# Halo tiles that may end behind the first V projection, in an eight-core decoder-layer kernel

### What is the reference?

```python
h = rms_norm(x, norm_gain)                       # tokens x 2048
proj = einsum('bsd,de->bse', h, w_in)            # 16384 columns
q, k, v, z_attn, u_pool, z_pool, gates = split(proj, ...)
q = rms_norm(q); k = rms_norm(k)                 # per head of 128
for g, (window, dilation) in enumerate(((128, 1), (512, 4), (2048, 16))):
    qg = partial_rope(q[:, :, g], pos); kg = partial_rope(k[:, :, g], pos)
    o_g, lse_g = dilated_window_attention(qg, kg, v[:, :, g], window, dilation)
attn = sum_g softmax_g(lse) * o_g
y_attn = (attn * silu(z_attn)) @ w_branch_attn
pool = concat_g((causal_mean(u_g, size_g) - u_g) @ pool_maps[g]) * pool_scale
y_pool = (pool * silu(z_pool)) @ w_branch_pool
merged = sigmoid(g_attn) * y_attn + sigmoid(g_pool) * y_pool
x = x + merged @ w_out
```

### Which lines change?

Tiles of tasks 12 to 23 need not be done before the first V: only tasks 9 to 11 are ended there. The other twelve may go on during the first V (group 1), K and Q, and are ended behind the first head's Q projection (`end_halo`). A tile's step now asks for 2.5 us of slack, by the model, behind its load (0.6 before), and the model's rate for large loads on SyncE's queue is 180 KB per us in place of 270. Steps of tiles 12 to 23 are taken only where ScalarE and VectorE are at most 3.0 us behind TensorE by the model, and 5.0 from the first V on (5.0 throughout before). The attention buffers that are used first (`vSb`, `kS0`, `qS0`, both `rot`) lie behind the halo's buffers; `stat`, `dfix` and `ident` lie in the table's second part. That part is loaded in `end_halo`, the first part where the whole table was loaded. Besides, the last output tile is computed and stored in one piece, not in two of 256 columns.

```diff
-            self.chan[eng] = max(self.chan[eng], at + 1.5) + kb / (270.0 if kb >= 1024 else 540.0)
+            rate = 180.0 if eng == "sp" else 270.0
+            self.chan[eng] = max(self.chan[eng], at + 1.5) + kb / (rate if kb >= 1024 else 540.0)
...
-        at = self.S.ready_at(c.reads, c.writes) + self.MARGIN
+        at = self.S.ready_at(c.reads, c.writes) + c.margin
...
-                    if t.cond.heavy and late <= t.cond.heavy and self.ready(t):
+                    if t.cond.heavy and late <= (self.low if t.cond.low else t.cond.heavy) and self.ready(t):
...
+        stat = zM.put("stat", [128, 3 * 24], F32)
+        dfix = zM.put("dfix", [128, 16], F32)
+        ident = zM.put("ident", [128, 128], BF16)
...
         vS2 = zB.put("vSc", [128, 24, 256], BF16)
-        vS1 = zB.put("vSb", [128, 12, 256], BF16)
...
+        ND_t = [zB.put(f"ND{i}", [128, 2, TOWN], F32) for i in range(2)]
+        zB.at = max(zB.at, R_at + 5 * 4 * D)
+        vS1 = zB.put("vSb", [128, 12, 256], BF16)
         kS[0] = zB.put("kS0", [128, 3072], BF16)
         qS[0] = zB.put("qS0", [128, 1024], BF16)
-        ND_t = [zB.put(f"ND{i}", [128, 2, TOWN], F32) for i in range(2)]
+        rot_t[1] = zB.put("rot1", [64, 1024], BF16)
         rot_t[0] = zB.put("rot0", [64, 1024], BF16)
...
-                yield Cond(reads=[xt.B[loaded[j]]], rings=[xn], heavy=XLATE)
+                yield Cond(reads=[xt.B[loaded[j]]], rings=[xn], heavy=XLATE, margin=2.5, low=j > 11)
...
-                    yield Cond(reads=[xn.B[slot[j]], B_id], rings=[pnd], heavy=XLATE)
+                    yield Cond(reads=[xn.B[slot[j]], B_id], rings=[pnd], heavy=XLATE, margin=2.5, low=j > 11)
...
+        TK.low = 3.0
+        x_tasks = [TK.spawn(x_task(j)) for j in range(9, 24)]
...
-        TK.drain()
+        TK.low = 5.0
+        for t in x_tasks[0:3]:
+            TK.finish(t)
+        TK.drain([t for t in TK.live if t not in x_tasks])
...
-        S.op("pool", lambda g: g.dma_start(out=tab[:], in_=tab_d), writes=[B_tab], dsem="dc5", kb=768)
+        S.op("pool", lambda g: g.dma_start(out=tab[:, 0:T_G[2]], in_=tab_d[:, 0:T_G[2]]), writes=[B_tab], dsem="dc5",
+             kb=336)
...
+        def end_halo():
+            if halo_done[0]:
+                return
+            halo_done[0] = True
+            for t in x_tasks:
+                TK.finish(t)
+            take_over([(f"xt{i}", xt.B[i]) for i in range(3)] + [("xt0", B_x8), ("xn0", xn.B[0]), ("xn1", xn.B[1]),
+                                                                 ("gb", B_gb)])
+            inherit(B_tab2, B_ub + [B_dfix, B_id] + B_st)
+            S.op("pool", lambda g: g.dma_start(out=tab[:, T_G[2]:], in_=tab_d[:, T_G[2]:]), writes=[B_tab2],
+                 dsem="dc6", kb=384)
...
                     ropes += proj_qk("q", g, h, u)
+                    end_halo()
                     attn_of[h] = attention(g, h, u, vi, n == 0, n == 2, ropes)
...
-                parts = [(0, 512)] if (cg, tt_) != (3, 7) else [(0, 256), (256, 256)]
-                for part, (c0, cn) in enumerate(parts):
...
+                for db in range(KC):
+                    mm(P[:], mT[:, db, ts_], wo[cg][:, db, :], db == 0, db == KC - 1, 512, [B_mT[db], B_wo[cg]], [BP])
+                stt(ob_t[oi][:], P[:], 0.5, xr_t[xi][:], ALU.mult, ALU.add, 512, [BP, xr.B[xi]], [ob.B[oi]])
```

More of the change, by code:

```diff
@@ L207, with __init__ @@
 class Cond:
-    __slots__ = ("reads", "writes", "rings", "after", "heavy")
-    def __init__(self, reads=(), writes=(), rings=(), after=(), heavy=0.0):
+    __slots__ = ("reads", "writes", "rings", "after", "heavy", "margin", "low")
+    def __init__(self, reads=(), writes=(), rings=(), after=(), heavy=0.0, margin=0.6, low=False):
         self.heavy = heavy
+        self.low = low
+        self.margin = margin
         self.reads = reads
@@ L225 @@
 class Tasks:
-    MARGIN = 0.6
     def __init__(self, S):
@@ L230, in __init__ @@
         self.live = []
+        self.low = 0.0
     def spawn(self, gen_fn):
@@ L246, in when @@
         c = t.cond
-        at = self.S.ready_at(c.reads, c.writes) + self.MARGIN
+        at = self.S.ready_at(c.reads, c.writes) + c.margin
         for r in c.rings:
             i = r.ctr % r.n
-            at = max(at, self.S.ready_at((), (r.B[i],)) + self.MARGIN)
+            at = max(at, self.S.ready_at((), (r.B[i],)) + 0.6)
         return at
@@ L364, in build_program @@
         mskb = place("mskb", [128, NMSK], BF16)
-        ident = place("ident", [128, 128], BF16)
         tab_at = pos[0]
@@ L370, in build_program @@
         halfb = place("halfb", [128, 32], F32)
-        stat = place("stat", [128, 3 * 24], F32)
-        dfix = place("dfix", [128, 16], F32)
         sq_t = [place(f"sq{i}", [128, 512], BF16) for i in range(2)]
@@ L390, in build_program @@
         uext1 = [zA.put("ub0", [128, UW], F32), zM.put("ub1", [128, UW], F32)]
+        stat = zM.put("stat", [128, 3 * 24], F32)
+        dfix = zM.put("dfix", [128, 16], F32)
+        ident = zM.put("ident", [128, 128], BF16)
         ptr_t = [zA.put(f"pt{i}", [128, TOWN], BF16) for i in range(2)]
         zB = Zone(R_at, R_size)
+        kS, qS, rot_t = [None, None], [None, None], [None, None]
         vS2 = zB.put("vSc", [128, 24, 256], BF16)
-        vS1 = zB.put("vSb", [128, 12, 256], BF16)
-        kS = [None, None]
-        qS = [None, None]
-        rot_t = [None, None]
         kS[1] = zB.put("kS1", [128, 3072], BF16)
         qS[1] = zB.put("qS1", [128, 1024], BF16)
-        rot_t[1] = zB.put("rot1", [64, 1024], BF16)
         E_t = [zB.put(f"E{i}", [128, 512], BF16) for i in range(3)]
+        ND_t = [zB.put(f"ND{i}", [128, 2, TOWN], F32) for i in range(2)]
+        zB.at = max(zB.at, R_at + 5 * 4 * D)
+        vS1 = zB.put("vSb", [128, 12, 256], BF16)
         kS[0] = zB.put("kS0", [128, 3072], BF16)
         qS[0] = zB.put("qS0", [128, 1024], BF16)
-        ND_t = [zB.put(f"ND{i}", [128, 2, TOWN], F32) for i in range(2)]
+        rot_t[1] = zB.put("rot1", [64, 1024], BF16)
         rot_t[0] = zB.put("rot0", [64, 1024], BF16)
@@ L777, in build_program @@
         tile_front[8].done = True
-        for j in range(9, 24):
-            TK.spawn(x_task(j))
+        TK.low = 3.0
+        x_tasks = [TK.spawn(x_task(j)) for j in range(9, 24)]
         u_pool(0)
@@ L796, in build_program @@
             zp_block(2 * gq + 1)
-        TK.drain()
+        TK.low = 5.0
+        for t in x_tasks[0:3]:
+            TK.finish(t)
+        TK.drain([t for t in TK.live if t not in x_tasks])
         SEQ_G = ((1, 2, 0), (2, 1, 0), (1, 2, 0), (2, 1, 0))
         pre_v = (load_wblock(CV + SEQ_G[0][0] * 1024), load_wblock(CV + SEQ_G[0][0] * 1024 + 128))
+        B_tab2 = Buf("tab2")
+        B_tabs = (B_tab, B_tab, B_tab2)
         inherit(B_tab, [B_pm] + B_ub)
-        S.op("pool", lambda g: g.dma_start(out=tab[:], in_=tab_d), writes=[B_tab], dsem="dc5", kb=768)
+        S.op("pool", lambda g: g.dma_start(out=tab[:, 0:T_G[2]], in_=tab_d[:, 0:T_G[2]]), writes=[B_tab], dsem="dc5",
+             kb=336)
         B_kS = [Buf("kS0"), Buf("kS1")]
@@ L809, in build_program @@
         B_ND = [Buf("ND0"), Buf("ND1")]
-        nx = len(xt_t)
-        old = ([(f"xt{i}", xt.B[i]) for i in range(nx)] + [("xt2", B_x8), ("xt0", B_x8), ("xn0", xn.B[0]), ("xn1", xn.B[1]), ("gb", B_gb)]
-               + [("ua0", B_ua[0]), ("ua1", B_ua[1]), ("ub0", B_ub[0]), ("pt0", ptr.B[0]), ("pt1", ptr.B[1])])
+        old = [("xt3", xt.B[3]), ("ua0", B_ua[0]), ("ua1", B_ua[1]), ("ub0", B_ub[0]), ("pt0", ptr.B[0]),
+               ("pt1", ptr.B[1])]
         new = ([(f"kS{i}", B_kS[i]) for i in range(2)] + [(f"qS{i}", B_qS[i]) for i in range(2)]
@@ L816, in build_program, with take_over @@
                + [(f"ND{i}", B_ND[i]) for i in range(2)])
[L817 to L820, removed]
+        def take_over(old):
+            for nn, nb in new:
+                for on, ob_ in old:
+                    if span[nn][0] < span[on][1] and span[on][0] < span[nn][1]:
+                        inherit(nb, [ob_])
+        take_over(old)
+        halo_done = [False]
+        def end_halo():
[9 more added lines that the diff above has]
+                 dsem="dc6", kb=384)
         def viewd(ap2, r):
@@ L879, in build_program, with rope_task @@
         tab1 = tab[:, T_G[1]:T_G[2]].rearrange("p (r l) -> p r l", r=4)
-        def rope_task(st, BD, ch, stts):
+        def rope_task(st, BD, ch, stts, Bt):
             c0, c1, t0 = ch
@@ L904, in gen @@
                 cst_ = 0.16 + n * 0.00053
-                tt(shp(rt_[0:32, 0:n]), shp(rt_[32:64, 0:n]), tv(32), ALU.mult, n, [Ba, Bb, B_tab], [Ba], cost=cst_)
-                tt(dv, dv, tv(0), ALU.mult, n, [BD, B_tab, Ba, Bb], [BD], cost=cst_)
+                tt(shp(rt_[0:32, 0:n]), shp(rt_[32:64, 0:n]), tv(32), ALU.mult, n, [Ba, Bb, Bt], [Ba], cost=cst_)
+                tt(dv, dv, tv(0), ALU.mult, n, [BD, Bt, Ba, Bb], [BD], cost=cst_)
                 tt(dv, dv, shp(rt_[0:32, 0:n]), ALU.add, n, [BD, Ba], [BD], cost=cst_)
```

(9 more changed lines are left out.)

### Where does the old version spend its time?

The page is one execution under the profiler, slowest core; times in us unless marked ns, Lnnn a source line. Parts: engine busy times, 40 slices in busy tenths (PEclk is TensorE's granted clock), DMA queues, the critical chain, the costliest instruction groups (busy, mean ns, idle before and its releaser), DMA issues.

```text
span 1583.4 us, 27047 instructions; the slowest of 8 cores (1577.0 to 1583.4 us)
## 1 busy us (share of the span) xinstructions
PE 1545.1 (98%) x10216; PEld 935.8 (59%) x10216; DVE 639.8 (40%) x840; ACT 602.3 (38%) x985; POOL 86.9 (5%) x168
## 2 busy tenths in 40 slices
PE   5889999999999999999999999999999999999997
PEld 4655668656864756849656964856544444444443
DVE  5777723165415445543164515354522211113211
ACT  3667535353435543455353435553631111110000
POOL 0000000000000000000000000000000101000000
PEclk8999999999999999999999999999999999999999
DMA  9798441123131143231123131243545556542983
GB/s 241 186 246 216 90 84 33 27 52 73 31 54 34 35 78 68 48 68 32 35 54 64 32 54 34 50 72 63 120 81 92 97 105 107 89 73 39 207 218 107
DMA packets 43073, 138.04 MB, mean 87 GB/s; under 512 B 7041, under 2 KB 8321, under 8 KB 39681
## 3 DMA queue, kind: packets, MB, share of 16 engines
q0 software_dynamic: 23552, 85.58, 32.1%
q1 hardware_dynamic: 14640, 42.29, 8.4%
q10 hardware_dynamic: 4754, 8.45, 1.9%
HBM read 206.86 MB, written 10.49 MB: 137 GB/s over the span
## 4 chain that ended last, share of the span: by engine, by line
PE 90%; DMA 4%; DVE 2%; ACT 2%; issue 1%; SPq 0%; DVEq 0%; ACTq 0%
PE p_pp L464 74%; PE p_pnd L464 6%; PE p_psc L464 5%; PE p_pS L464 3%; DMA s_xt<-xh 3%; DMA pt_spill<-s_pt 1%; DVE s_ub L475 1%; ACT s_xn L545 1%; PE p_pnd L568 1%; ACT s_rr L468 1%; DVE s_xn L479 0%; DMA s_rot<-s_qS 0%; DMA s_rot<-s_kS 0%; ACT s_jk L545 0%; DVE s_kS L475 0%
## 5 line engine op out<-in xcount | busy, mean ns | idle before, releaser
L464 PE MATMUL p_pp<-s_hTo,s_wr 128*128 128x512 bf16 (+4 forms) x3616 | 765.1, 365 | 10.4 <-DMA s_wr<-w_in 4.4
L464 PEld LDWEIGHTS p_pp<-s_hTo,s_wr 128*128 128x128 bf16 x3616 | 343.1, 99 | 368.0 <-issue 16.2
L479 DVE SCALAR_TENSOR_TENSOR s_kS<-p_pp,s_cst,s_rr 128x512 bf16<-128x512 f32 (+1 forms) x96 | 94.6, 986 | 271.1 <-ACT s_rr L468 236.6
L464 PE MATMUL p_pp<-s_wr,s_hTo 128*128 128x256 bf16 x1536 | 175.4, 273 | 1.4 <-DVE s_qS L479 1.4
L464 PEld LDWEIGHTS p_pp<-s_wr,s_hTo 128*128 128x128 bf16 x1536 | 160.7, 119 | 8.0 <-issue 1.7
L464 PE MATMUL p_pp<-s_wr,s_hTh 128*128 128x256 bf16 x1344 | 159.5, 273 | 0.0
L464 PE MATMUL p_pp<-s_hTh,s_wr 128*128 128x512 bf16 (+1 forms) x768 | 155.2, 352 | 0.0
L468 ACT ACTIVATE s_rr<-p_pS 128x512 f32<-128x512 f32 x144 | 83.6, 580 | 181.8 <-PE p_pS L464 172.9
L464 PEld LDWEIGHTS p_pp<-s_wr,s_hTh 128*128 128x128 bf16 x1344 | 145.3, 137 | 1.9
L468 ACT ACTIVATE s_rr<-s_rr 128x512 f32<-128x512 f32 x208 | 128.5, 618 | 19.7 <-ACT s_rr L468 1.1
L487 POOL DMA_DIRECT2D s_wr<-w_in x128 | 67.7, 529 | 1212.1 <-PE p_pp L464 760.9
(11 more groups left out here) (75 smaller groups left out, 1203.8 us busy)
## 6 DMA issues: line engine op xcount, KB each, us to landing
s_wr<-w_in POOLq DMA_DIRECT2D x128, 512.0 KB, 5.1
s_xt<-xh SPq DMA_DIRECT2D x23, 1024.0 KB, 9.4
s_wr<-w_y POOLq DMA_DIRECT2D x16, 512.0 KB, 4.9
s_wo<-w_out POOLq DMA_DIRECT2D x16, 512.0 KB, 7.4
s_xr<-xh ACTq DMA_DIRECT2D x32, 256.0 KB, 7.5
out<-s_ob SPq DMA_DIRECT2D x31, 256.0 KB, 6.0
pt_spill<-s_pt SPq DMA_DIRECT2D x8, 256.0 KB, 6.5
s_pT<-pt_spill SPq DMA_DIRECT2D x1, 2048.0 KB, 12.3
```

The source lines that it names most:

```text
L464: S.op("pe", lambda t: t.matmul(out, lhsT=lhsT, rhs=rhs, start=start, stop=stop), reads=reads, writes=writes, cost=n / 2400.0 + 0.0025)
L479: S.op("dve", lambda v: v.scalar_tensor_tensor(out=out, in0=in0, scalar=scalar, in1=in1, op0=op0, op1=op1), reads=reads, writes=writes, co ...
```

### How fast was the old version?

| what | us |
|---|---|
| median of 3 runs (1584.89 to 1585.62) | 1585.2 |
| the profiled execution's own time | 1585.16 |
| its span on the slowest core (core 4) | 1583.4 |
| spans of the 8 cores | 1577.0 to 1583.4 |
| TensorE busy | 1545.1 (98%) |
| VectorE busy | 639.8 (40%) |
| ScalarE busy | 602.3 (38%) |

### Did it help?

About level: a run takes 0.34% less time than it did.

| | before | after |
|---|---|---|
| median of all runs, us | 1585.05 (6 runs) | 1580.34 (6 runs) |
| time of the profiled execution, us | 1585.16 | 1582.06 |
| its span on the slowest core, us | 1583.4 (core 4) | 1580.5 (core 6) |
| mean span of the eight cores, us | 1579.8 | 1575.9 |

The ratio of after to before is 0.9966, with a 95% interval of 0.9952 to 0.9981: faster by 0.34%, 5.4 us between the means of the runs that it compares. In two of the six runs of after, and in one of before, a die had a lower clock, and the ratio leaves them out. The profiled execution of after is the slowest of the four that remain (1577.4 to 1582.06 us).

A forecast was written before the change was run, and what follows sets the result against it. TensorE was taken to bound the kernel where the change acts. Gains of 6 to 8 us in the pooling stage, 1 to 2 us of new waits and about nothing at the last output gave 1579.4 us, within 1575 to 1585.5.

The forecast's parts named there:

- TensorE's waits in the pooling stage set what there is to win: Pooling stage: ending tiles behind V is worth only what it takes from TensorE's waits there, 6 to 8 us.
- the slack makes the gain, and the limit about 1 us of it: Pooling stage: slack and slower modelled load take most of 4.4 + 2.5 us, the lateness limit perhaps half of 2.3.
- the loosened drain is worth nothing by itself: Drain before the first V: it costs nothing now, since matmuls follow the last transposes without a gap.
- room for some four tiles in the first V: First V: ScalarE busy 5.07 and VectorE 2.88 of 20.9 us, leaving room for some four tiles.
- The way to a slower time that I named: Behind the first Q: too many held-back tiles, forced end waits tile by tile, about 1590 us; slower overall given 0.13.
- The new waits, put at 1 to 2 us on ScalarE and VectorE: V and K/Q: tiles slipping past the pooling stage bring ScalarE and VectorE work, 1 to 2 us of new waits.
- The last output in one piece, put at about nothing: Kernel's end: longer eviction and store, but no 2.03 us wait for the first half's store; about nothing.
- the predicted sum (6 us less): Whole kernel: all gains and losses together, some 6 us less, for 1579.4 us.
- The loss behind the gap: Pooling stage, behind the long wait: slower transposes and matmuls at the lower clock cost about 2.5 us more.

### Why was the prediction right, and which of its reasons were wrong?

**The main cause.** The kernel became faster because steps of halo tiles are no longer put into the streams while ScalarE and VectorE lag by more than 3.0 us (5.0 before), which pays because what is held back may run behind the start of the first V. With the limit and the later end, but the old slack and the old modelled rate, the kernel has the whole gain: ratio to before 0.9965 (0.9955 to 0.9976), against 0.9966 for the full change. With the later end alone, by the old rules, it is 0.9994 (0.9984 to 1.0004); these two kernels differ in the limit only, and the second V projection, whose start marks the end of all work that the change moves, starts 4.5 us earlier with it (276.65 to 272.13 us, means of the eight cores). With limit and slack, but all tiles ended before the first V, the kernel took 1604.65 us, 21 us more than before.

**That TensorE's waits in the pooling stage set what there is to win: right.** I put the waits for scaled halo tiles, for a sigmoid buffer and the lower clock behind them at a gain of 6 to 8 us. Between 76 and 340 us TensorE waited 6.9 us per core before; with the full change and the table load moved aside it waited 1.85 us, and the second V started 7.2 us earlier (277.41 to 270.18 us, means of eight cores).

**That the slack makes the gain, and the limit about 1 us of it: wrong.** It was this step that failed. I read the wait as one for a late load, which it was, and concluded that more slack behind loads would be the cure, with the limit taking half of the 2.3 us for a sigmoid buffer. Slack alone, with the later end, took the waits for scaled tiles away, but it left tiles' steps ahead of the pooling branch's own evictions, and TensorE waited 3.7 us for the sigmoid buffer, more than the 2.3 us before; the second V started 1.2 us earlier than with the later end alone, ratio 0.9982 (0.9971 to 0.9992). The limit alone took the waits for scaled tiles away (0.3 us is left, on one core) and left 1.0 to 1.2 us of those for the sigmoid buffer. The load behind the longest wait landed when it had before (105.8 us, 105.9 before): the tile's step came later, at 109.23 us in place of 106.06.

**That the loosened drain is worth nothing by itself: right, and short of the point.** The drain cost no wait before, and loosening it alone gave 0.9994. But it is the room in V, with ScalarE busy for 18.25 of 25.20 us and TensorE never idle, that lets the limit hold tiles back. I expected room for some four tiles in the first V; four and a half came there, and two more in K and Q. The way to a slower time that I named, a forced end behind the first Q with waits tile by tile, did not come: no wait stands there.

**The new waits, put at 1 to 2 us on ScalarE and VectorE: mis-sized, and in the wrong place.** The second part of the rotation table waits in GpSimd's queue for the last halo tile until 211.8 us, and the weights of the second head's K stand behind it: TensorE waits 2.2 us on the slowest core, and its next eight matmuls take 3.38 in place of 1.89 us. With the table load put behind those weights, and nothing else moved, the stretch from the first K to the second V took 71.82 in place of 74.69 us on the mean of the cores, and the ratio to before was 0.995 (0.9936 to 0.9963). So the table load cost about 2.9 us of the 7.2. The Trainium skill, "DMA: Bandwidth & Descriptors", section "Anatomy of one DMA — SWDGE (gpsimd) path", says that a DMA's wait for a semaphore happens on the issuing sequencer, before dispatch. The trace agrees: the queue issued nothing between 177.6 and 211.8 us, and three weight loads in the 1.7 us after the table's. This may also have hidden what the slack is worth: with the later table load, slack and limit together reach the second V at 270.18 us, the limit alone at 272.13 us. That is one execution of each, with the cores of the latter from 269.4 to 275.3 us, and the intervals of the two ratios touch; it is not shown.

**The last output in one piece, put at about nothing: mis-sized.** From the end of the last matmul to the end of the span it takes 7.02 us in place of 8.43 (means of eight cores), and 8.35 us with the two pieces put back. Of these 1.4 us the wait for the first half's store, which I saw, gave 0.5 us; 0.85 us came from the waits on semaphores that GpSimd no longer has to go through behind the last landing. In the total time it does not show: the one run with two pieces took 1579.43 us, within those of the change (1577.4 to 1582.06 us).

That the predicted sum (6 us less) came out close to the measured 5.4 us was in part luck: the gain in the pooling stage was as large as I had put it, but for the most part by the limit and not by the slack, and a new wait that was too small in the sum and a tail that was missing from it went in opposite directions.

What stays open: why the limit without the slack leaves waits of 0.7 to 3.2 us per core behind ScalarE's copies of turned tiles; why the kernels with slack wait up to 1.6 us for a buffer of the pooling branch (`s_zs`) at 78 us, which those without it hardly do; whether the limit without the slack could do without the later end; and whether another limit than 3.0 us is better. None of these was tried.

### What carries over to other kernels?

Where optional work shares engines with evictions that the bottleneck waits for, look for what holds it back when those engines lag, and for a stage with idle engines that can take what was held back: here the later room without the holding back gave nothing, and the holding back without the later room cost 21 us. Before a load is put into a queue with a late condition, look at what stands behind it: a table needed much later held up weights needed at once. And look at the end of the program before the last output is split: here the second piece waited for the first one's store, and its semaphore stood ahead of 14 others in the closing waits. A second piece with a buffer of its own was not tried.

### What did the runs show that was not expected?

A gap of one length is not always followed by the lower clock. Before the change, at the same place in the stream, TensorE waited 3.57 us for a tile on core 0 and 3.62 us on core 6:

```profile
110.82 0.61 PE L568 MATMUL p_pnd<-s_ident,s_xn 128*128 128x128 bf16 x8 [3.57 <-DVE s_xn L479]
110.54 1.01 PE L568 MATMUL p_pnd<-s_ident,s_xn 128*128 128x128 bf16 x8 [3.62 <-DVE s_xn L479]
```

On core 0 the transposes took 0.61 us and the eight matmuls behind them 1.89 us, with a granted clock of 1.00 from 105 to 112 us; on core 6 they took 1.01 and 3.62 us, with 0.81. Even the 2.22 us on core 6 after the change were followed by slower matmuls. The loss behind the gap, which I put at about 2.5 us, is thus that of some cores: five of eight before the change (1, 2, 4, 6 and 7).

A store of half the size gained little or nothing at the end of the kernel. From issue to landing the last store took 2.64 us with 256 KB after the change, 2.71 us with 128 KB before it, and 1.89 us with 128 KB where the two pieces were put back (means of eight cores). More time passes behind the landing: 3.30 us to the end of the span with one piece, 4.15 us with two, and 3.00 us of either are a drain of GpSimd.

The same program waits very differently on different cores. In the kernel with neither slack nor limit, TensorE waited 4.6, 4.6, 4.7 and 3.3 us for scaled halo tiles on cores 1, 3, 5 and 7, and 1.4, 2.2, 1.3 and 0.8 us on cores 0, 2, 4 and 6; the second V starts at 277.8 to 280.7 us on the former and at 274.0 to 274.4 us on the latter. The order of the streams is the same on all, and the wait hangs on when each core's loads land: the load behind it landed at 105.3 to 107.3 us on the former and at 99.1 to 102.3 us on the latter. What sets one core ahead of another the traces don't say.
